# Second rows of the expert stage scaled by ScalarE and summed by GpSimd, and the second norm's vector loaded per group

## The chip, the cores and the metric

One core of one Trainium2 chip runs the whole program. The metric is the device time of a run in microseconds; lower is better. The core has TensorE, VectorE, ScalarE, GpSimd, the queue of SyncE (SP) that issues plain transfers, and 16 DMA engines. GpSimd issues the indirect transfers (gathers).

## The reference

One layer step for 1,024 prompt rows and 64 sample rows (8 sequences of 8) of width 1,024. All of it is float32.

```
xn = rmsnorm(x);  u, q, k, v, f, gate_a, gate_b = split(xn @ w_in)
pool = pooling mixer(u);  attn = forgetting attention(q, k, v, logsigmoid(f))
h  = x + (sigmoid(gate_a) * (pool @ wp) + sigmoid(gate_b) * (attn @ wa)) @ w_out
hn = rmsnorm(h, norm_ffn_g)
q  = hn @ w_query                      # 8 heads, two half keys each
idx, score = the 16 best of 128 x 128 product keys, per head and row
g  = softmax(score)
a  = gelu(sum_d hn[c,d] * peer_u[idx[c,h,k], d])        # first rows
y  = h + sum_{h,k} g * a * peer_v[idx[c,h,k], :]        # second rows
```

So each row picks 128 experts (8 heads x 16), and each pick reads one row of `peer_u` and one of `peer_v`, 4 KB each, at an index that is computed.

## The kernel before

The rows are nine tiles of up to 128 (tile 4 holds the 64 sample rows), in three groups: tiles 0 and 1, tiles 2 to 4, tiles 5 to 8. Within a group the mixers, the merge, `w_out`, the second norm, the queries and the choice of the experts are laid out as slots by `lay_out`, each slot a list of stages. Every engine runs the same list of slots and takes its own part of each stage, so the list is the order of work on every queue.

The expert stage runs beside all that as a counter of *picks*, n = 0 to 1,087 (128 a tile, 64 for tile 4, where two picks share one gather). `spread` deals the slots of the later groups over the picks (`DUE`), and each engine runs `picks(n)` and then the stages due at n.

Pick n on its way: GpSimd gathers 128 rows of `peer_u` into `ubuf[n % 8]` (line 975), 512 KB in all. VectorE multiplies them with the tile's normed rows and sums to one number a row (`dot`, line 2401). After four picks ScalarE takes the gelu (line 1987) and VectorE multiplies by the softmax weight into `gw` (line 2408). At a later pick number, `VSLOT`, GpSimd gathers the 128 rows of `peer_v` into `vbuf` (line 987, 8 buffers in turn), and they are weighed by one of two engines:

- VectorE: `acc = vbuf * gw + acc` (line 2422).
- TensorE: ScalarE makes a diagonal matrix of the 128 weights (line 1997), TensorE multiplies it with `vbuf` and sums in PSUM, `pY` (line 1717; two matmuls, which the profile shows as four).

At the end of a tile VectorE adds `pY` to `acc` (`rows_done`, line 2434). Tiles 3 and 5 have no second rows gathered. They are done together in a dense pass from pick 712 on: weights as one-hot products (VectorE 2459 and 2462, ScalarE 1958 and 1970, TensorE 1674), and then the whole table `peer_v` read through and multiplied (line 1690).

The planner has three tables with one number per 32 picks: `TAKEN`, how many second rows are weighed there, `OWN`, how many of them by VectorE. GpSimd's queue is in order: at pick n it waits until the dot of pick n-8 is done, gathers `ubuf`, then for each second row of this pick waits until the buffer's last reader is done and gathers `vbuf`.

```
while v < NV and len(VAT.get(n, [])) < 2 and VPICK[v] + LAG <= n and (v + 0.5 < target or latest[v] <= n):
    k = VPICK[v] - START[tile_of(VPICK[v])]
    owed += OWN[n // WIN] / max(1, TAKEN[n // WIN])
    on_dve = k < 4 or (k > 4 and owed >= 0.5)
    owed -= on_dve
    ON_DVE[VPICK[v]], ON_PE[VPICK[v]] = on_dve, not on_dve
```

During two spans of picks (708 to 773 and 904 to 958) the dot reads the normed rows from a copy in PSUM instead of SBUF. The vector `norm_ffn_g` is loaded once at the start into `gf`, broadcast to 128 partitions (512 KB).

Of the kernel before, what the change touches and what calls it, by code (L numbers as in the profile page):

```python
# [22 lines left out]
def build(nc, x_prompt, x_sample, cache_k, cache_v, cache_logf, state_pool, page_table, norm_mix_g, w_in,  # L23
# [216 lines left out]
    def lay_out(g):  # L240
# [168 lines left out]
        for k, i in enumerate(tiles):  # L409
            at = e + ((5, 7)[k] - 3 if k < 2 else (12 + 2 * w if n > 2 else 0) + 4 * (k - 2))  # L410
            put(e - 1 if k < 2 else at - 2, "hx_load", i)
            for pc in range(4):
# [199 lines left out]
    OWN = [0, 0, 3, 9, 14, 4, 22, 6, 4, 15, 21, 7, 21, 20, 18, 13, 13, 15, 8, 0, 0, 2, 2, 0, 4, 16, 23, 8, 0, 0, 10, 8, 13, 8, 7]  # L612
    assert sum(TAKEN) >= NV
# [8 lines left out]
    VAT, VSLOT, ON_DVE, ON_PE = {}, {}, [False] * NPK, [False] * NPK  # L622
    v, target, owed = 0, 0.0, 0.0
# [21 lines left out]
    CPE, CDV = [0], [0]  # L645
    for n in range(NPK):
        CPE.append(CPE[-1] + ON_PE[n])
        CDV.append(CDV[-1] + ON_DVE[n])


    with ExitStack() as top:
# [22 lines left out]
        gf = sb("gf", [P, D])  # L674
# [142 lines left out]
        hnn = R3[:, 0:2 * D].rearrange("p (a n) -> p a n", a=2)  # L817

# [38 lines left out]
        def keys(g):  # L857
# [5 lines left out]
        c_sel, c_hr, c_one, gain_in, ones_out, sk_in, skT_d, skT_c = (  # L863
            sem(x) for x in ("c_sel", "c_hr", "c_one", "gain_in", "ones_out", "sk_in", "skT_d", "skT_c"))
# [6 lines left out]
        gx_in = sem("gx_in")  # L871
# [18 lines left out]
        lt_d, lt_c, g_rows, kt_d, ss_d, sm_d, se_d, sn_d, pT_d, pc_d, so_d, so_c = (  # L890
            sem(x) for x in ("lt_d", "lt_c", "g_rows", "kt_d", "ss_d", "sm_d", "se_d", "sn_d", "pT_d", "pc_d", "so_d", "so_c"))
# [14 lines left out]
        u_used, v_pe, v_dve, gel_d, w_d, dg_d, y_d = (  # L906
            sem(x) for x in ("u_used", "v_pe", "v_dve", "gel_d", "w_d", "dg_d", "y_d"))
# [25 lines left out]
        with nc.Block() as block:  # L933
            @block.gpsimd
            def _(pool):
# [29 lines left out]
                for n in range(NPK + LAG):  # L965
# [13 lines left out]
                    for m in VAT.get(n, ()):  # L979
                        t, v = tile_of(m), CV[m]  # L980
                        if v >= RING:
                            if ON_DVE[VPICK[v - RING]]:
# [7 lines left out]
                        ).then_inc(v_in[v % RING], 16)  # L990

            @block.sync
            def _(sp):
# [12 lines left out]
                def consts_b():  # L1006
                    sp.dma_start(gqk[:, 0, :], q_norm_g.to_broadcast([P, DH])).then_inc(gain_in, 16)
                    sp.dma_start(gqk[:, 1, :], k_norm_g.to_broadcast([P, DH])).then_inc(gain_in, 16)
                    sp.wait_ge(c_one, 1)
# [7 lines left out]
                    sp.dma_start(gf[:], norm_ffn_g.to_broadcast([P, D])).then_inc(gain_in, 16)  # L1017
# [188 lines left out]

                def h_store(i):
# [65 lines left out]
                def picks(n):  # L1273
                    for t in range(NT + 1):
# [4 lines left out]
                        if t in AO and n == VEND[t] + 3:  # L1279
# [16 lines left out]
            def _(pe):  # L1296
# [432 lines left out]
            def _(act):  # L1729
# [243 lines left out]
                def picks(n):  # L1973
# [38 lines left out]
            def _(dve):  # L2012
# [53 lines left out]
                def qk_nm(g, j, i):  # L2066
# [235 lines left out]
                def h_nm(i):  # L2302
# [3 lines left out]
                    dve.wait_ge(gain_in, 128)  # L2306
# [61 lines left out]
                def fin_b(t, e, w):  # L2368
# [56 lines left out]
                def rows_done(t):  # L2425
# [7 lines left out]
                    dve.wait_ge(v_dve, CDV[ENDS[t]])  # L2433
                    dve.tensor_tensor(a, pY[0:rows].rearrange("p a n -> p (a n)"), a, ALU.add).then_inc(y_d, 1)
# [50 lines left out]
                dve.memset(R4[:, 0:SEQ], 1.0).then_inc(c_one, 1)  # L2485
# [43 lines left out]
```

## Time and profile before

| | |
|---|---|
| median of 3 runs | 3598.8 us (3595.45 to 3605.01) |
| profiled execution: span from first to last instruction | 3525.3 us |
| its own time | the page gives the span alone |
| busy: TensorE / VectorE / ScalarE / GpSimd | 3075.5 / 2608.8 / 931.3 / 2245.0 us |
| second rows: VectorE / TensorE | 313 / 519 |
| moved | 1261.64 MB, mean 358 GB/s |

The runs' time has launch and end around the span. Busy time of an engine counts its instructions; issue of transfers, waits and register work are not in it. Matmul records overlap, so their busy time is not their pace.

### The profile page before, as it was taken

Reading aid. Unit: us, or ns where it says so; the run is one execution under the profiler, and the core shown is the slowest. Engines: PE = TensorE matmul, PEld = TensorE weight load, DVE = VectorE, ACT = ScalarE, POOL = GpSimd, SP = SyncE. Lnnn points to the kernel's source line nnn. Section 1 sums busy time; section 2 is a strip of 40 time slices with the busy share of each in tenths; the row PEclk is TensorE's granted clock in tenths of the full one; section 3 lists DMA queues with packets and bytes.
Section 4 is the critical chain, followed back from the end, with each engine's and each line's share of the span. In section 5 each row is a group of like instructions: output and inputs, shape, how many; then the busy total and the mean of one; then the engine's idle time right before and its main releaser. Section 6 shows DMA issues by size and latency. Waiting matters only on the chain.

```text
span 3525.3 us, 32998 instructions
## 1 busy us (share of the span) xinstructions
PE 3075.5 (87%) x9102; PEld 1566.2 (44%) x9102; DVE 2608.8 (74%) x6263; ACT 931.3 (26%) x2285; POOL 2245.0 (64%) x1942
## 2 busy tenths in 40 slices
PE   7897797899988898977999896559998799999998
PEld 4665344467645343433444331125543345644333
DVE  2217877697769888878898899879966768964555
ACT  2112332422223432154222231116510114620000
POOL 0006643577646767888876667777777766777775
PEclk9898798767999999998999998869999899999999
DMA  6349986799999999999999999999999999999999
GB/s 156 101 144 371 380 283 219 272 397 364 403 329 386 384 396 338 382 348 353 390 376 407 399 380 372 380 373 408 383 409 409 409 409 409 396 396 409 409 409 377
DMA packets 426301, 1261.64 MB, mean 358 GB/s; under 512 B 61064, under 2 KB 106792, under 8 KB 426107
## 3 DMA queue, kind: packets, MB, share of 16 engines
q0 software_dynamic: 276480, 1006.76, 74.0%
q1 hardware_dynamic: 141701, 247.01, 20.4%
q10 hardware_dynamic: 7936, 5.77, 0.5%
q8 instruction: 74, 1.21, 0.1%
q14 instruction: 110, 0.89, 0.1%
HBM read 1230.09 MB, written 29.29 MB: 357 GB/s over the span
## 4 chain that ended last, share of the span: by engine, by line
PE 46%; DMA 15%; POOL 11%; DVE 9%; issue 6%; SPq 2%; ACT 2%; ACTq 0%; DVEq 0%; POOLq 0%
PE pY L1717 15%; DMA vbuf<-in_peer_v_dram,idx 8%; POOL ubuf L975 7%; PE pb L1690 7%; PE pb L1585 6%; POOL vbuf L987 5%; PE pb L1339 3%; PE pb L1603 3%; DVE ubuf L2401 3%; PE pb L1674 3%; PE pb L1631 2%; DMA ubuf<-in_peer_u_dram,idx 2%; PE pb L1442 1%; PE pb L1558 1%; DVE acc L2422 1%
## 5 line engine op out<-in xcount | busy, mean ns | idle before, releaser
L975 POOL DMA_INDIRECT ubuf<-in_peer_u_dram,idx x1088 | 1277.7, 1174 | 874.0 <-DVE idx L2385 296.7
L2401 DVE CUSTOM_DVE_ANT_0 ubuf<-ubuf,hnf 128x1024 f32<-128x1024 f32 x967 | 1168.0, 1221 | 319.4 <-DMA ubuf<-in_peer_u_dram,idx 314.4
L1717 PE MATMUL pY<-vbuf,dg 128*128 128x512 f32 (+1 forms) x2076 | 1058.1, 641 | 226.5 <-DMA vbuf<-in_peer_v_dram,idx 152.4
L987 POOL DMA_INDIRECT vbuf<-in_peer_v_dram,idx x832 | 964.2, 1159 | 390.4 <-issue 202.2
L1717 PEld LDWEIGHTS pY<-vbuf,dg 128*128 128x128 f32 (+1 forms) x2076 | 379.4, 195 | 719.9 <-issue 470.5
L1690 PE MATMUL pb<-R 128*128 128x512 f32 x1024 | 463.8, 598 | 1.0 <-ACT R L1970 1.0
L2422 DVE SCALAR_TENSOR_TENSOR acc<-vbuf,gw,acc 128x1024 f32<-128x1024 f32 x313 | 401.8, 1284 | 45.2 <-DMA vbuf<-in_peer_v_dram,idx 41.3
L1585 PE MATMUL pb<-R 128*128 128x256 f32 (+2 forms) x1152 | 364.4, 477 | 7.6 <-DMA R<-in_w_in_dram 5.6
L1987 ACT ACTIVATE gel<-dots 128x4 f32<-128x4 f32 x272 | 55.4, 204 | 988.3 <-DVE dots L2401 987.1
L1690 PEld LDWEIGHTS pb<-R 128*128 128x128 f32 x1024 | 196.8, 193 | 248.1 <-issue 248.1
L1585 PEld LDWEIGHTS pb<-R 128*128 128x128 f32 x1152 | 222.6, 194 | 145.9 <-issue 95.0
L1997 ACT ACTIVATE dg<-ident,gw 128x128 f32<-128x128 f32 (+1 forms) x519 | 190.5, 384 | 352.9 <-DVE gw L2408 300.1
L1631 PE MATMUL pb<-R 128*128 128x256 f32 (+2 forms) x768 | 250.2, 482 | 9.7 <-DMA R<-in_w_query_dram 9.0
L1339 PE MATMUL pb<-R 128*128 128x512 f32 (+1 forms) x432 | 195.7, 599 | 11.1 <-DVE R L2042 11.1
L1631 PEld LDWEIGHTS pb<-R 128*128 128x128 f32 x768 | 149.1, 197 | 102.2 <-issue 68.3
L1674 PEld LDWEIGHTS pb<-R 128*128 128x128 f32 x1024 | 129.3, 192 | 71.8 <-ACT R L1958 43.5
L2401 DVE CUSTOM_DVE_ANT_0 ubuf<-ubuf,pb 128x1024 f32<-128x1024 f32 x121 | 146.5, 1211 | 10.9 <-DMA ubuf<-in_peer_u_dram,idx 10.9
L1958 ACT ACTIVATE R<-R 128x64 f32<-128x64 f32 x512 | 134.7, 336 | 11.9 <-DVE R L2462 11.7
L1674 PE MATMUL pb<-R 128*128 128x64 f32 x1024 | 135.0, 275 | 2.9 <-ACT R L1958 2.4
L1987 ACT ACT_TABLE_LOAD x106 | 136.0, 1283 | 2.1 <-issue 0.2
L1603 PE MATMUL pb<-R 128*128 128x512 f32 (+1 forms) x288 | 129.1, 610 | 4.4 <-DVE R L2285 4.0
L1339 PEld LDWEIGHTS pb<-R 128*128 128x128 f32 (+1 forms) x432 | 78.1, 186 | 107.1 <-issue 94.3
(260 smaller groups left out, 2745.1 us busy)
## 6 DMA issues: line engine op xcount, KB each, us to landing
R<-in_peer_v_dram SPq DMA_DIRECT2D x128, 512.0 KB, 6.8
R<-in_w_in_dram SPq DMA_DIRECT2D x12, 2048.0 KB, 19.5
R<-in_w_in_dram SPq DMA_DIRECT2D x24, 1024.0 KB, 12.1
R<-in_w_query_dram SPq DMA_DIRECT2D x24, 1024.0 KB, 17.3
ubuf<-in_peer_u_dram,idx POOLq DMA_INDIRECT x1088, 10.0
vbuf<-in_peer_v_dram,idx POOLq DMA_INDIRECT x832, 11.2
R<-in_w_out_dram SPq DMA_DIRECT2D x12, 1024.0 KB, 9.9
R<-in_x_prompt_dram SPq DMA_DIRECT2D x16, 512.0 KB, 7.9
```

What stands on the lines that cost most here:

```text
L975: pool.indirect_dma_start(out=ubuf[:, n % RING, :], out_offset=None, in_=peer_u[0], in_offset=bass.IndirectOffsetOnAxis(ap=idx[:, t % NI, ...
L987: pool.indirect_dma_start(out=vbuf[:, v % RING, :], out_offset=None, in_=peer_v[0], in_offset=bass.IndirectOffsetOnAxis(ap=idx[:, t % NI, ...
L1339: ins = pe.matmul(pb[0:rows, 2 + o % 3, :], xnT(g)[:, c, cols(i)], wr[j % 2][:, c, :], start=(c == 0), stop=(c == KD - 1))
L1585: ins = pe.matmul(pb[:, out % 5, 0:N], w_four(x)[:, d % NG, kk * P:(kk + 1) * P], rhs, start=(d == 0), stop=(d == last))
L1603: ins = pe.matmul(pb[0:rows, b0 + half, :], mixedT(g)[:, c, cols(i)], w_rows(12 + c // 2)[:, c % 2, half * 512:(half + 1) * 512], start=(c ...
L1631: ins = pe.matmul(pb[:, 2 * (e % 2) + c, 0:N_[g]], w_cols(x)[:, d, c * P:(c + 1) * P], hnT(g)[:, d, :], start=(d == 0), stop=(d == KD - 1))
L1674: ins = pe.matmul(pb[:, 4, c:c + NB], oh_a[o % OHR][:, a, :], oh_b[o % OHR][:, a, :], start=True, stop=True)
L1690: ins = pe.matmul(pb[:, 2 * j + c, :], dw[j][:, b % NB, :], vr[u % VRR][:, c * 512:(c + 1) * 512], start=(b % NB == 0), stop=(b % NB == NB ...
L1717: ins = pe.matmul(pY[0:rows, half, :], dg[:, CPE[m] % RDG, 0:rows], vbuf[:, v % RING, half * 512:(half + 1) * 512], start=first, stop=(t ! ...
L1987: act.activation(gel[:, q % 2, :], dots[:, q % 2, :], ACT.Gelu).then_inc(gel_d, 1)
L2401: dve.tensor_tensor_reduce(ubuf[:, n % RING, :], ubuf[:, n % RING, :], hn, 1.0, 0.0, ALU.mult, ALU.add, dots[:, q % 2, n % GRP:n % GRP + 1 ...
L2422: dve.scalar_tensor_tensor(a, vbuf[:, v % RING, :], gw[:, t % NI, k:k + 1], a, ALU.mult, ALU.add).then_inc(v_dve, 1)
```

## The change

A third table, `BY_POOL`, says how many second rows per 32 picks go neither to VectorE nor to TensorE. For each of those ScalarE scales `vbuf` in place by the weights, and GpSimd adds it to a tile of its own, `accp` (the first of a tile is copied). GpSimd does so eight picks after the row's own pick number, or just before its buffer is gathered into again, behind the gathers of that pick. `rows_done` adds `accp` to `acc`. The place for `accp` in SBUF is that of `gf`; the vector is now loaded once per group into a region that the merge has just left (`gf_load`), behind a wait for the group's last merge. Five semaphores are replaced by waits that exist already.

```diff
@@ lay_out
+            if k == 0:
+                put(at + 1, "gf_load", g)
@@ planner
     TAKEN = [18, 15, 15, 14, 14, 4, 22, 8, 34, 30, 42, 33, 21, 35, 29, 13, 13, 19, 28, 16, 16, 8, 18, 37, 22, 32, 32, 50, 26, 30, 36, 28, 30, 24, 20]
     OWN = [0, 0, 3, 9, 14, 4, 22, 6, 4, 15, 21, 7, 21, 20, 18, 13, 13, 15, 8, 0, 0, 2, 2, 0, 4, 16, 23, 8, 0, 0, 10, 8, 13, 8, 7]
+    BY_POOL = [0, 0, 0, 4, 5, 2, 5, 2, 3, 3, 3, 3, 3, 3, 3, 0, 0, 3, 4, 5, 5, 3, 5, 5, 5, 4, 3, 5, 5, 5, 5, 5, 5, 3, 0]
...
-            ON_DVE[VPICK[v]], ON_PE[VPICK[v]] = on_dve, not on_dve
+            owed_p += BY_POOL[n // WIN] / max(1, TAKEN[n // WIN])
+            on_pool = not on_dve and owed_p >= 0.5 and tile_of(VPICK[v]) != S and 4 < k < NPICK - TOPK
+            owed_p -= on_pool
+            ON_DVE[VPICK[v]], ON_POOL[VPICK[v]], ON_PE[VPICK[v]] = on_dve, on_pool, not (on_dve or on_pool)
...
+    POOL_AT = {}
+    for k, m in enumerate(VPICK):
+        if ON_POOL[m]:
+            n = VSLOT[m] + RING
+            POOL_AT.setdefault(min(n, VSLOT[VPICK[k + RING]] - 1) if k + RING < NV else n, []).append(m)
@@ GpSimd
+                def weigh(m):
+                    t, v = tile_of(m), CV[m]
+                    first = CPO[m] == CPO[START[t]]
+                    if first and CPO[m]:
+                        last = max(x for x in GATHERED if CPO[ENDS[x]] > CPO[START[x]] and x < t)
+                        pool.wait_ge(y_d, AO[last] + 1)
+                    elif CPO[m]:
+                        pool.wait_ge(v_pool, CPO[m])
+                    pool.wait_ge(vs_d, CPO[m] + 1)
+                    if first:
+                        pool.tensor_copy(accp[:], vbuf[:, v % RING, :]).then_inc(v_pool, 1)
+                    else:
+                        pool.tensor_tensor(accp[:], vbuf[:, v % RING, :], accp[:], ALU.add).then_inc(v_pool, 1)
...
+                            elif ON_POOL[VPICK[v - RING]]:
+                                pool.wait_ge(v_pool, CPO[VPICK[v - RING]] + 1)
...
+                    for m in POOL_AT.get(n, ()):
+                        weigh(m)
@@ SP
-                    sp.dma_start(gf[:], norm_ffn_g.to_broadcast([P, D])).then_inc(gain_in, 16)
+                def gf_load(g):
+                    sp.wait_ge(mg_d, 16 * (g + 1))
+                    sp.dma_start(gf, norm_ffn_g.to_broadcast([P, D])).then_inc(gf_in, 16)
@@ ScalarE, picks(n)
+                    for m in VAT.get(n - 1, ()):
+                        if ON_POOL[m]:
+                            t, k, v = tile_of(m), m - START[tile_of(m)], CV[m]
+                            act.wait_ge(w_d, m // GRP + 1)
+                            act.wait_ge(v_in[v % RING], 16 * (v // RING + 1))
+                            act.activation(vbuf[:, v % RING, :], vbuf[:, v % RING, :], ACT.Copy,
+                                           scale=gw[:, t % NI, k:k + 1]).then_inc(vs_d, 1)
@@ VectorE, h_nm, fin_b and rows_done
-                    dve.wait_ge(gain_in, 128)
+                    dve.wait_ge(gf_in, 16 * (TG[i] + 1))
...
+                        if CPO[ENDS[t - NI]]:
+                            dve.wait_ge(v_pool, CPO[ENDS[t - NI]])
...
+                    if CPO[ENDS[t]] > CPO[START[t]]:
+                        dve.wait_ge(v_pool, CPO[ENDS[t]])
+                        step(dve.tensor_tensor(a, a, accp[0:rows, :], ALU.add))
```

The other lines put `accp` where `gf` was, `gf` at `R4[:, 0:D]`, count the picks of each engine, and replace the waits on `c_one`, `c_hr` and `lt_c` by waits on VectorE's own step counter or on `von_d`.

## Rows read from the trace of the kernel before

**Rows 1.** The page: busy time of the engines, and rate in 40 equal slices.
```profile
PE 3075.5 (87%) x9102; PEld 1566.2 (44%) x9102; DVE 2608.8 (74%) x6263; ACT 931.3 (26%) x2285; POOL 2245.0 (64%) x1942
...
GB/s 156 101 144 371 380 283 219 272 397 364 403 329 386 384 396 338 382 348 353 390 376 407 399 380 372 380 373 408 383 409 409 409 409 409 396 396 409 409 409 377
```

**Rows 2.** The page: the chain that ended last, shares of the span by engine.
```profile
PE 46%; DMA 15%; POOL 11%; DVE 9%; issue 6%; SPq 2%; ACT 2%; ACTq 0%; DVEq 0%; POOLq 0%
```

**Rows 3.** Stretches, line 975 alone: GpSimd's busy us and count, clock, DMA share, GB/s.
```profile
2362.00:2447.00 85.00, 32.30 (x32) 0.97 1.03 408
2447.00:3525.00 1078.00, 379.26 (x336) 0.98 1.02 402
```

**Rows 4.** Stretches: length; busy (count) of PE, PEld, DVE, ACT, POOL; clock, DMA, GB/s.
```profile
571.00:734.00 163.00, 131.22 (x432) 75.45 (x432) 124.24 (x290) 51.88 (x112) 88.52 (x70) 0.72 0.79 275
...
1054.00:1206.00 152.00, 126.64 (x392) 70.05 (x391) 135.22 (x466) 53.61 (x109) 108.00 (x97) 0.93 1.01 376
1206.00:1390.00 184.00, 172.31 (x437) 76.25 (x435) 159.09 (x374) 61.31 (x120) 118.57 (x105) 0.98 1.00 374
1390.00:1490.00 100.00, 91.27 (x240) 42.19 (x241) 89.79 (x191) 13.25 (x42) 79.87 (x67) 0.95 1.03 375
...
1576.00:1685.00 109.00, 88.67 (x219) 36.04 (x218) 91.40 (x209) 45.68 (x83) 88.68 (x67) 0.86 0.99 354
...
2362.00:2447.00 85.00, 83.85 (x377) 51.15 (x376) 77.61 (x193) 50.30 (x178) 63.59 (x64) 0.97 1.03 408
2447.00:2687.00 240.00, 233.85 (x747) 118.41 (x748) 187.62 (x458) 75.52 (x258) 176.72 (x161) 1.00 1.02 399
2687.00:3139.00 452.00, 416.79 (x1325) 211.37 (x1324) 349.51 (x780) 138.99 (x471) 320.40 (x289) 0.97 1.02 404
3139.00:3525.00 386.00, 355.99 (x806) 151.51 (x804) 195.18 (x299) 33.15 (x109) 260.87 (x230) 0.99 1.01 402
```

**Rows 5.** Line 975's durations (ns, min/median/max), and a held gather in time (us).
```profile
L975 POOL DMA_INDIRECT ubuf<-in_peer_u_dram,idx x1088: 932/939/9212, 284.8 to 3487.8; - x182
...
2382.00 1.89 POOL L975 DMA_INDIRECT ubuf<-in_peer_u_dram,idx  x1 [0.30 <-issue]
2382.06 0.68 DVE L2459 TENSOR_TENSOR R<-iota,R 128x512 f32<-128x512 f32 x1
```

**Rows 6.** The chain by line, from 2362 and from 1576, with a piece of each.
```profile
by line: PE pY L1717 43.6%; DMA ubuf<-in_peer_u_dram,idx 28.5%; PE pb L1674 23.7%; ACT R L1958 4.9%; DVE ubuf L2401 2.9%; issue 1.9%; ACT L1987 1.5%; PE pb L1650 1.0%; DVE i L2326 0.7%; DVE i L2319 0.7%; DVE R L2459 0.7%; DVE eq L2320 0.6%;
...
2405.07 1.77 PE pY L1717 x4
...
by line: POOL vbuf L987 39.8%; POOL ubuf L975 30.1%; issue 22.2%; DMA vbuf<-in_peer_v_dram,idx 14.7%
...
1604.50 5.26 POOL ubuf L975
```

**Rows 7.** Groups by shape: count, busy us, mean ns, idle before.
```profile
L975 POOL DMA_INDIRECT ubuf<-in_peer_u_dram,idx x1088 | 1277.7, 1174 | 874.0 <-DVE idx L2385 296.7 <-issue 291.1 <-DVE dots L2401 286.3
L2401 DVE CUSTOM_DVE_ANT_0 ubuf<-ubuf,hnf 128x1024 f32<-128x1024 f32 x967 | 1168.0, 1221 | 319.4 <-DMA ubuf<-in_peer_u_dram,idx 314.4
...
L1997 ACT ACTIVATE dg<-ident,gw 128x128 f32<-128x128 f32 x464 | 173.7, 390 | 351.9 <-DVE gw L2408 300.1 <-PE pY L1717 50.3 <-issue 0.9
...
L1970 ACT ACTIVATE R<-pb 128x512 f32<-128x512 f32 x64 | 38.2, 597 | 127.2 <-PE pb L1674 127.2
```

**Rows 8.** Groups by shape, GpSimd: its select on 128 and on 8 columns.
```profile
L945 POOL TENSOR_SCALAR_AFFINE_SELECT ident<-ident 128x128 f32<-128x128 f32 x1 | 0.3, 288 | 0.2 <-POOL causalT L942 0.2
...
L948 POOL TENSOR_SCALAR_AFFINE_SELECT causal<-causal 8x8 bf16<-8x8 bf16 x1 | 0.2, 182 | 0.0
```

**Rows 9.** DMA issues: KB each, median us from issue to landing.
```profile
ubuf<-in_peer_u_dram,idx POOLq DMA_INDIRECT x1088, 10.0
...
hnf<-hn_scratch SPq DMA_DIRECT2D x8, 512.0 KB, 9.7
```

**Rows 10.** The chain from 960: the output matmuls of the second group.
```profile
965.09 27.75 PE pb L1603 x64
```

More of the change, by code:

```diff
@@ L621, in build @@
         latest[v] = bound
-    VAT, VSLOT, ON_DVE, ON_PE = {}, {}, [False] * NPK, [False] * NPK
-    v, target, owed = 0, 0.0, 0.0
+    VAT, VSLOT, ON_DVE, ON_PE, ON_POOL = {}, {}, [False] * NPK, [False] * NPK, [False] * NPK
+    v, target, owed, owed_p = 0, 0.0, 0.0, 0.0
     for n in range(NPK + LAG):
@@ L673, in build @@
         gx = sb("gx", [P, KD])
-        gf = sb("gf", [P, D])
+        accp = sb("accp", [P, D])
         wf = sb("wf", [P, KD, H])
@@ L817, in build @@
         hnn = R3[:, 0:2 * D].rearrange("p (a n) -> p a n", a=2)
+        gf = R4[:, 0:D]
         qTp = R4[:, 0:2048].rearrange("p (a c t) -> p a c t", a=2, c=2)
@@ L860, in build @@
         skb = [pb[:, 5, :], pY[:, 0, :], pY[:, 1, :], pb[:, 5, :]]
-        c_sel, c_hr, c_one, gain_in, ones_out, sk_in, skT_d, skT_c = (
-            sem(x) for x in ("c_sel", "c_hr", "c_one", "gain_in", "ones_out", "sk_in", "skT_d", "skT_c"))
+        c_sel, gain_in, ones_out, sk_in, skT_d, skT_c = (
+            sem(x) for x in ("c_sel", "gain_in", "ones_out", "sk_in", "skT_d", "skT_c"))
         dve_s, act_s = sem("dve_s"), sem("act_s")
@@ L889, in build @@
         vc_in = [sem("vc_in0"), sem("vc_in1")]
-        lt_d, lt_c, g_rows, kt_d, ss_d, sm_d, se_d, sn_d, pT_d, pc_d, so_d, so_c = (
-            sem(x) for x in ("lt_d", "lt_c", "g_rows", "kt_d", "ss_d", "sm_d", "se_d", "sn_d", "pT_d", "pc_d", "so_d", "so_c"))
+        lt_d, g_rows, kt_d, ss_d, sm_d, se_d, sn_d, pT_d, pc_d, so_d, so_c = (
+            sem(x) for x in ("lt_d", "g_rows", "kt_d", "ss_d", "sm_d", "se_d", "sn_d", "pT_d", "pc_d", "so_d", "so_c"))
         kt_c = [sem("kt_c0"), sem("kt_c1")]
@@ L905, in build @@
         v_in = [sem(f"v_in{k}") for k in range(RING)]
-        u_used, v_pe, v_dve, gel_d, w_d, dg_d, y_d = (
-            sem(x) for x in ("u_used", "v_pe", "v_dve", "gel_d", "w_d", "dg_d", "y_d"))
+        u_used, v_pe, v_dve, v_pool, vs_d, gel_d, w_d, dg_d, y_d = (
+            sem(x) for x in ("u_used", "v_pe", "v_dve", "v_pool", "vs_d", "gel_d", "w_d", "dg_d", "y_d"))
         hnf_in = [sem("hnf_in0"), sem("hnf_in1")]
@@ L963, in _ @@
                           allow_small_or_imprecise_dtypes=True).then_inc(c_sel, 1)
-                for n in range(NPK + LAG):
+                def weigh(m):
[11 more added lines that the diff above has]
+                        pool.tensor_tensor(accp[:], vbuf[:, v % RING, :], accp[:], ALU.add).then_inc(v_pool, 1)
+                for n in range(NPK + LAG + RING):
                     if n < NPK:
@@ L1355, in f_mm @@
                     pe.wait_ge(qkc_d, OQ[g, 1, LAST[g]] + 1)
-                    pe.wait_ge(gain_in, 128)
+                    pe.wait_ge(gain_in, 112)
                     for c in range(KD):
@@ L1492, in lb @@
                     if gg == 0:
-                        pe.wait_ge(c_hr, 2)
+                        pe.wait_ge(von_d, 1)
                         pe.wait_ge(mx_d, SCN[g])
@@ L2049, in v_ones @@
                         dve.wait_ge(c_sel, 18)
-                        dve.reciprocal(rcnt[:], rcnt[:]).then_inc(c_hr, 1)
-                        dve.tensor_copy(head_rows[:], same_head[:, :, 0:1].to_broadcast([H, H, DH])).then_inc(c_hr, 1)
+                        step(dve.reciprocal(rcnt[:], rcnt[:]))
+                        step(dve.tensor_copy(head_rows[:], same_head[:, :, 0:1].to_broadcast([H, H, DH])))
                     dve.wait_ge(x_sqd, LAST[g] + 1)
@@ L2233, in s_gate @@
                     dve.wait_ge(lt_d, b + 1)
-                    dve.tensor_copy(lfr[:, 0:PAST], pb[0:H, 4, :]).then_inc(lt_c, 1)
-                    dve.wait_ge(lt_c, b + 1)
+                    step(dve.tensor_copy(lfr[:, 0:PAST], pb[0:H, 4, :]))
                     step(dve.tensor_copy(lfr[:, PAST:ALLK], lfs[:, b * DSEQ:(b + 1) * DSEQ]))
@@ L2483, in picks @@
                             rows_done(t)
-                dve.memset(R4[:, 0:SEQ], 1.0).then_inc(c_one, 1)
+                step(dve.memset(R4[:, 0:SEQ], 1.0))
                 step(dve.memset(i16[:, :, 0:1], 0))
```

15 lines of the change are left out of this document (7 added, 8 removed).

## The prediction

> **What bounds the kernel now.** I read the page's shares first. TensorE leads, and in the page's last third the bytes stand at one figure, 409 GB/s, in eight of thirteen slices [rows 1]. The chain that ended last is TensorE's by under a half, with the DMA, GpSimd and VectorE behind it [rows 2]. That invites moving weighs off TensorE. The second view is the stretches, cut at pick slots: the n-th gather of line 975 is slot n, so 2447 us is slot 752 (the 336 gathers behind it are the last of 1,088) and 2362 us is slot 720 [rows 3]; the other cuts are counted alike. Here [rows 4] the reader is to see two limits beside TensorE.
>
> First the DMA engines. From 1054 us on their share is 0.99 to 1.03, and no row passes 409 GB/s [rows 1, 4]. The bytes stay, so a faster engine gains there only up to that rate: 240 us x 10/409 = 6 us in the stretch from 2447, 452 x 5/409 = 6 from 2687, 386 x 7/409 = 7 from 3139.
>
> Second GpSimd's own queue. A gather costs its instruction and then 0.30 us of issue [rows 5]. So from 2362 to 2447 the 64 gathers fill 63.6 + 64 x 0.30 = 83 of 85 us; from 1390 to 1490 they fill 100 of 100, and from 1576 to 1685 109 of 109, where the chain is GpSimd's [rows 6]. From 2447 it is 225 of 240, from 2687 407 of 452, from 3139 330 of 386. The page's 64% [rows 1] leaves the issue out.
>
> **What moves.** The planner's rule, worked out with the new table, gives GpSimd 118 picks (the title's 116 is near enough). They do not lie as the table has them: `owed_p` also grows at slots where no pick may be taken (all of tile 4, and where VectorE has every pick), and the debt is paid at the next tile's start. So 27 adds stand at slots 722 to 748, one in each, and one at 750: 28 in the stretch from 2362. Thirteen of tile 1's stand at 284 to 297. By stretch: 4 from 571, 17 from 1054, 4 from 1206, 3 from 1390, 6 from 1576, 13 from 2447, 17 from 2687, 20 from 3139; the other 6 lie between.
>
> *Removed from TensorE*: 118 weighs of four matmul records, each 1.77 us where TensorE is the chain [rows 6]: 209 us of a queue that is the chain for under a half of the span.
>
> *Added to ScalarE*: a scale of 128x1024 for a diagonal of 128x128. The diagonal takes 390 ns, a copy of 128x512 597 [rows 7]; by that slope (0.54 ns a column) it is 0.87 us, by twice the larger 1.2. I take 1.15, the diagonal being the nearer operation: +0.76 x 118 = 90 us. In the fullest stretch ScalarE goes from 50 to 71 of 85 us [rows 4]. The scale stands some seven slots ahead of its add, which covers it; without that cover each add would start up to 1.15 us later.
>
> *Added to GpSimd*: 112 adds of two tensors and 6 copies, 128x1024. No such row exists. GpSimd's select takes 288 ns for 128 columns and 182 for 8 [rows 8]: 0.88 ns a column, so 1.08 us for 1,024 columns and one input. With two inputs read together that is the lower bound, one after the other 2.16. A gather takes 0.94 us as a rule, and 1.89 where VectorE's operations on two inputs of SBUF stand beside it [rows 5]; its mean is 1.17 [rows 7], so 0.24 of hold. At the least, then, 1.08 + 0.24 = 1.3; at the most 2.16 and a whole dot of VectorE's, 1.22 [rows 7]: 3.4. I take 2.16 + 0.24 = 2.4, since a row with one input already runs a column at a time. Nothing at all, or less, is excluded: the queue is one, and the gathers stand in it. (The Trainium skill, "GPSIMD Engine Reference", section 3.1, measures an add of 2,048 columns at 4,497 ns; half of that, 2.25 us, is an estimate from that page, which would make the sum below some 12 us smaller. No row here shows it.)
>
> Behind an add every later gather waits, and VectorE's dots behind those. The add's wait for ScalarE costs little: the next gather waits for the dot of the slot that the scale follows.
>
> **The sum**, adds at 2.4 us against the free time of each stretch [rows 4]:
> - From 2362: 28 x 2.4 = 67, 2 free. GpSimd's lead absorbs some once: 8 slots of 2.66 us are 21 us, of which a gather in flight takes 10 [rows 9], so 10 to spare. +55. A slot then costs two gathers and an add, 2.5 + 2.4 = 4.9 us for 2.66. TensorE's relief is worth nothing here, as GpSimd is the one waited for; and the rate falls below its 408, which is not made good later, at the ceiling.
> - From 2447: 13 x 2.4 = 31, 15 free, the lead spent: +13.
> - From 2687 and 3139: 41 and 48 against 45 and 56 free, but unevenly placed: +8.
> - From 1576: 6 x 2.4 = 14, none free. Part of this fill is single gathers of over 5 us [rows 6], which a pause may shorten: +6.
> - From 1054 and 1390: 41 against 15 free and a lead of 10, and 7 against none. TensorE's relief (17 weighs, 30 us, of which the ceiling lets 152 x 33/409 = 12 through) takes most of it back: +6.
> - From 571 and 1206, where GpSimd has room: 8 weighs freed, 14 us, somewhat over half of it on the chain: -8.
> - The rest: six more adds of 1.2 us on VectorE, the last of them at the very end: +2. The vector's load, 0.5 MB once before, comes three times: 1 MB at 409 GB/s is 2.6 us, less a quieter start: +2. It waits for the last merge, as do the 64 output matmuls, which take 27.75 us until the norm comes [rows 10]; a load of its size lands in 9.7 [rows 9]. Behind it in SP's queue stand the stores of the normed rows, which come later still. If it took 20 us longer, the norm would be some 2 us late in each group. The merged semaphores cost nothing: each waits for an earlier step of the same queue.
>
> Together +84. The profiled span was 3525.3 us and the runs' median 3598.8; the 73.5 between lie around the span and stay. 3598.8 + 84 = 3683. At 1.3 us an add the terms are 24, 2, 0, 3, -4, -8, 4: +21, 3620. At 3.4: 83, 29, 28, 20, 36, -8, 4: +192, 3791.
>
> **Rivals.**
> 1. *GpSimd's queue becomes the bound*, chiefly in the burst: 3683 (3640 to 3740). For it the full stretches; against it that the price is bounded and not shown. Chance 0.50.
> 2. *VectorE and GpSimd hold each other up*, so that an add costs 3.4 us: 3791. For it the 1.89 us gather; against it that the median gather is not held [rows 5], and that the dots of the burst read one input from PSUM. Chance 0.18. (The Trainium skill, same page, section 8, says that GpSimd shares its SBUF interfaces with VectorE and contends with instructions of two SBUF inputs; by it this case holds outside the burst. The held gather agrees in kind.)
> 3. *The add is cheap*, 1.3 us or less, and only the burst shows: 3600 to 3620. Chance 0.18.
> 4. *TensorE's relief decides*, and the time falls. The weighs freed and the ceiling allow 8 + 12 + 7 + 5 + 3 + 6 + 6 + 7 = 54 us over the stretches; with the burst's 24 and the rest's 4 against it, 26 remain: 3573. It decides only if an add is near 1.3 us and the full stretches are the DMA engines pushing back, so that a pause loses nothing. The gather of 5.26 us speaks for that, the mean of 0.99 from 2362 on against it. Chance 0.14.
>
> A measurement of this kernel tells some 0.3% (11 us) from no change. Faster by that: rival 4 and a little more, 0.15. Within it: the lower half of rival 3, 0.10. Slower: 0.75. The range from 3585 to 3790 leaves out most of rival 4 and the upper part of 2, two in ten. The likeliest case alone has 3640 to 3740.
>
> **What would show it.** GpSimd's adds of 128x1024 at 1.3 to 3.4 us, mean near 2.4. Slots 720 to 751, counted by line 975, in some 140 us for 85, at a rate well under 400 GB/s and with the chain there on GpSimd. Some 472 records fewer at TensorE's weigh. From 2687 on still 400 GB/s or more. It is wrong if the burst takes under 110 us, or if the stretches before 1781 get shorter by over 20 us together.

## The result, and the profile after

The changed kernel takes 3751.8 us (median of 4 runs, 3739.4 to 3770.6) where the kernel before takes 3597.1 beside it: a ratio of 1.044, with a 95% interval of 1.041 to 1.047. Slower, by 155 us; the forecast was 3683, in a range of 3585 to 3790.

One number has to be put right before the traces are compared. The profiled execution of the changed kernel has a span of 3737.6 us and a time of 3739.4: only 1.8 us lie around a span, not 73.5. So the profiled execution of before (span 3525.3) was shorter than any timed one (the shortest of all runs of before took 3573). The run `gf_only` below is the kernel before in all but the norm's vector and the semaphores, at a usual time (span 3598.1), and stands as "before" wherever stretches are compared.

The page of the changed kernel, busy time and rate (it answers to [rows 1]):

```profile
PE 3000.0 (80%) x8630; PEld 1546.0 (41%) x8630; DVE 2808.9 (75%) x6269; ACT 1020.5 (27%) x2285; POOL 2546.3 (68%) x2060
...
GB/s 144 109 182 385 334 278 225 318 365 393 370 369 298 307 370 361 336 325 328 375 380 392 395 365 356 356 298 244 301 382 409 409 409 395 321 374 400 400 389 367
```

Beside the page of before, TensorE has 75 us less to do, GpSimd 301 more, and VectorE 200 more, although VectorE got only six new instructions. Its groups by shape say where that comes from (the columns are those of [rows 7]):

```profile
L991 POOL TENSOR_TENSOR accp<-vbuf,accp 128x1024 f32<-128x1024 f32 x112 | 270.0, 2410 | 52.6 <-ACT vbuf L2029 49.0 <-issue 1.7
L2029 ACT ACTIVATE vbuf<-vbuf,gw 128x1024 f32<-128x1024 f32 x118 | 133.6, 1137 | 56.7 <-DMA vbuf<-in_peer_v_dram,idx 40.3 <-DVE gw L2449 14.8 <-issue 1.5
L2442 DVE CUSTOM_DVE_ANT_0 ubuf<-ubuf,hnf 128x1024 f32<-128x1024 f32 x967 | 1243.8, 1300 | 306.5 <-DMA ubuf<-in_peer_u_dram,idx 283.0 <-issue 15.8 <-ACT gel L2022 1.3
L2442 DVE CUSTOM_DVE_ANT_0 ubuf<-ubuf,pb 128x1024 f32<-128x1024 f32 x121 | 146.6, 1212 | 6.4 <-DMA ubuf<-in_peer_u_dram,idx 4.7 <-issue 1.6
L2503 DVE TENSOR_TENSOR R<-iota,R 128x512 f32<-128x512 f32 x128 | 116.4, 909 | 51.6 <-remote 31.2 <-PE pb L1709 10.7 <-issue 9.2
```

The add takes 2.41 us (2.4 forecast), the scale 1.137 (1.15). The dot that reads the rows from SBUF went from 1221 to 1300 ns in the mean, the one that reads them from PSUM stayed at 1212. In time (start, length in us), three adds and what VectorE was at:

```profile
1193.67 3.56 DVE L2442 CUSTOM_DVE_ANT_0 ubuf<-ubuf,hnf 128x1024 f32<-128x1024 f32 x1
1193.77 2.36 POOL L991 TENSOR_TENSOR accp<-vbuf,accp 128x1024 f32<-128x1024 f32 x1
...
2482.44 2.75 DVE L2506 TENSOR_TENSOR R<-iota,R 128x256 f32<-128x256 f32 x1
2482.53 2.36 POOL L991 TENSOR_TENSOR accp<-vbuf,accp 128x1024 f32<-128x1024 f32 x1
...
2487.19 1.21 DVE L2442 CUSTOM_DVE_ANT_0 ubuf<-ubuf,pb 128x1024 f32<-128x1024 f32 x1
2487.76 2.36 POOL L991 TENSOR_TENSOR accp<-vbuf,accp 128x1024 f32<-128x1024 f32 x1
```

A dot of 1.22 us takes 3.56 and a comparison of 0.42 takes 2.75. Each held dot of the trace ends 1.08 or 1.09 us behind the end of an add, wherever in the add it began, and the longest takes 4.00: the operation stands until the add has ended and then does nearly all of its own work. The third pair is a dot with one input in PSUM: neither it nor the add is longer. In the mean the add is hardly longer for what it meets, but 22 of the 112 take 2.50 to 3.11 us, and each of these ends 2.20 to 2.22 us behind the end of an operation of VectorE: it waited in its turn.

Where the time went, by stretches of the changed kernel (columns of [rows 4]). The first two rows are slots 256 to 303 and 304 to 351, the third 416 to 447, and the last four 720 to 751, 752 to 831, 832 to 975 and 976 to the end:

```profile
1057.50:1258.10 200.60, 127.31 (x371) 71.31 (x369) 176.75 (x499) 74.22 (x125) 157.00 (x115) 0.80 0.87 305
1258.10:1434.50 176.40, 152.63 (x368) 66.90 (x368) 154.33 (x348) 54.76 (x103) 129.96 (x109) 0.93 0.98 363
1628.90:1755.30 126.40, 89.39 (x204) 35.20 (x205) 100.02 (x209) 50.30 (x85) 97.58 (x74) 0.78 0.89 308
2451.20:2600.30 149.10, 82.87 (x328) 67.33 (x328) 140.96 (x230) 82.41 (x210) 132.28 (x93) 0.58 0.72 241
2600.30:2871.50 271.20, 228.49 (x642) 114.35 (x643) 201.30 (x432) 78.00 (x225) 211.12 (x174) 0.90 0.95 360
2871.50:3338.60 467.10, 397.57 (x1236) 206.28 (x1235) 371.05 (x770) 150.66 (x465) 363.76 (x305) 0.91 0.99 382
3338.60:3737.60 399.00, 338.23 (x729) 140.20 (x727) 229.72 (x303) 46.85 (x112) 317.49 (x250) 0.96 0.99 390
```

Slots 720 to 751 take 149 us, at 241 GB/s, and the chain there (start, length in us) is GpSimd's, with an add in nearly every slot, some 5.1 us apart:

```profile
by line: POOL accp L991 41.2%; POOL ubuf L1003 21.4%; POOL vbuf L1017 20.0%; issue 10.1%; DMA ubuf<-in_peer_u_dram,idx 3.0%; DVE gw L2449 1.1%; DVE ubuf L2442 0.8%; POOL accp L989 0.7%; DVE i L2358 0.4%; DVE eq L2359 0.4%; DVE v L2362 0.3%;
...
2477.52 2.36 POOL accp L991
2482.53 2.36 POOL accp L991
2487.76 2.36 POOL accp L991
```

That much was forecast. The other large loss was not: slots 256 to 303, 200.6 us where `gf_only` takes 154.8. And the add does wait for its scale (GpSimd's waits: total us, times, longest):

```profile
POOL accp L991 <- ACT vbuf L2029: 49.0, 10, 11.7
POOL accp L989 <- ACT vbuf L2029: 20.2, 3, 9.2
```

### The profile page after: what moved, and what is told of

The parts are those of the page before. It is cut to its first block and busy times, and to the rows that moved or that the text cites. A ratio compares the mean times of both kernels' runs of the same rounds, so it can differ in the third digit from the quotient of the medians.

```text
span 3737.6 us, 32198 instructions
## 1 busy us (share of the span) xinstructions
PE 3000.0 (80%) x8630; PEld 1546.0 (41%) x8630; DVE 2808.9 (75%) x6269; ACT 1020.5 (27%) x2285; POOL 2546.3 (68%) x2060
## 3 DMA queue, kind: packets, MB, share of 16 engines
q8 instruction: 70, 1.15, 0.1%
## 5 line engine op out<-in xcount | busy, mean ns | idle before, releaser
L2442 DVE CUSTOM_DVE_ANT_0 ubuf<-ubuf,hnf 128x1024 f32<-128x1024 f32 x967 | 1243.8, 1300 | 306.5 <-DMA ubuf<-in_peer_u_dram,idx 283.0
L1752 PE MATMUL pY<-vbuf,dg 128*128 128x512 f32 (+1 forms) x1604 | 889.9, 687 | 347.7 <-DMA vbuf<-in_peer_v_dram,idx 232.8
L1752 PEld LDWEIGHTS pY<-vbuf,dg 128*128 128x128 f32 (+1 forms) x1604 | 305.1, 205 | 778.3 <-issue 421.5
L1725 PEld LDWEIGHTS pb<-R 128*128 128x128 f32 x1024 | 199.9, 196 | 256.1 <-issue 251.9
L991 POOL TENSOR_TENSOR accp<-vbuf,accp 128x1024 f32<-128x1024 f32 x112 | 270.0, 2410 | 52.6 <-ACT vbuf L2029 49.0
L1620 PEld LDWEIGHTS pb<-R 128*128 128x128 f32 x1152 | 222.2, 194 | 147.7 <-issue 96.5
L1709 PE MATMUL pb<-R 128*128 128x64 f32 x1024 | 172.7, 326 | 108.3 <-ACT R L1993 98.9
L1709 PEld LDWEIGHTS pb<-R 128*128 128x128 f32 x1024 | 164.4, 239 | 167.8 <-ACT R L1993 123.6
L2039 ACT ACTIVATE dg<-ident,gw 128x128 f32<-128x128 f32 (+1 forms) x401 | 147.3, 382 | 240.3 <-DVE gw L2449 207.8
L1374 PE MATMUL pb<-R 128*128 128x512 f32 (+1 forms) x432 | 199.2, 609 | 8.9 <-DVE R L2084 8.9
L1666 PEld LDWEIGHTS pb<-R 128*128 128x128 f32 x768 | 149.6, 198 | 102.8 <-issue 67.3
L2503 DVE TENSOR_TENSOR R<-iota,R 128x512 f32<-128x512 f32 x128 | 116.4, 909 | 51.6 <-remote 31.2
L2029 ACT ACTIVATE vbuf<-vbuf,gw 128x1024 f32<-128x1024 f32 x118 | 133.6, 1137 | 56.7 <-DMA vbuf<-in_peer_v_dram,idx 40.3
```

What stands on the lines that cost most here:

```text
L991: pool.tensor_tensor(accp[:], vbuf[:, v % RING, :], accp[:], ALU.add).then_inc(v_pool, 1)
L1374: ins = pe.matmul(pb[0:rows, 2 + o % 3, :], xnT(g)[:, c, cols(i)], wr[j % 2][:, c, :], start=(c == 0), stop=(c == KD - 1))
L1620: ins = pe.matmul(pb[:, out % 5, 0:N], w_four(x)[:, d % NG, kk * P:(kk + 1) * P], rhs, start=(d == 0), stop=(d == last))
L1666: ins = pe.matmul(pb[:, 2 * (e % 2) + c, 0:N_[g]], w_cols(x)[:, d, c * P:(c + 1) * P], hnT(g)[:, d, :], start=(d == 0), stop=(d == KD - 1))
L1709: ins = pe.matmul(pb[:, 4, c:c + NB], oh_a[o % OHR][:, a, :], oh_b[o % OHR][:, a, :], start=True, stop=True)
L1725: ins = pe.matmul(pb[:, 2 * j + c, :], dw[j][:, b % NB, :], vr[u % VRR][:, c * 512:(c + 1) * 512], start=(b % NB == 0), stop=(b % NB == NB ...
```

## The experiments

Two theories are set against each other. Theory Q, the forecast's: an add costs the time that it takes in GpSimd's queue. Theory V: it costs through VectorE, which it holds up. Each ratio is to runs of the kernel before on the same chip, with its 95% interval.

**The sum left out (`relief`).**

```diff
-                    if first:
-                        pool.tensor_copy(accp[:], vbuf[:, v % RING, :]).then_inc(v_pool, 1)
-                    else:
-                        pool.tensor_tensor(accp[:], vbuf[:, v % RING, :], accp[:], ALU.add).then_inc(v_pool, 1)
+                    pool.memset(accp[:] if first else accp[:, 0:8], 0.0).then_inc(v_pool, 1)
```

> The sum is left out: ScalarE still scales the 118 rows, but GpSimd only clears 8 columns of its tile in place of each add (1,024 for the first of a tile), so the 118 rows are missing from the output. Theory Q (GpSimd's queue: an add costs 2.4 us of a queue that is full) and theory V (the hold: while an add runs, VectorE's operations on SBUF wait, 196 us in all) agree here, that the whole loss goes: TensorE's relief alone remains. Both expect 3545 to 3600 us; the ceiling on the gain that I worked out before was 54 us. If it stays over 3650, ScalarE's scale or the waits for it are a cost that neither names.

3650.3 us, 1.012 (1.007 to 1.017). A miss for both: 52 us stay with no add at all. GpSimd now waits 143 us for ScalarE:

```profile
POOL accp L988 <- ACT vbuf L2026: 143.4, 35, 10.8
```

**A pause of GpSimd in place of the add (`pause`).** In place of the same four lines:

```diff
+                    for j in range(16):
+                        ins = pool.memset(accp[:, 64 * j:64 * j + 64], 0.0)
+                    ins.then_inc(v_pool, 1)
```

> In place of each add GpSimd clears its tile in 16 pieces of 64 columns (141 ns each by the row of a clear of 64 columns, so 2.3 us in all, nearly what the add takes), and reads nothing; the 118 rows are missing from the output. GpSimd's queue is as full as with the adds, but a clear has no input that could hold VectorE. Theory Q: as the changed kernel, 3700 to 3750 us, and the burst (slots 720 to 751) again in 140 us or more. Theory V: most of the loss goes, 3620 us or less, and VectorE's mean for a dot from SBUF falls from 1300 back to about 1221 ns.

3684.2 us, 1.024 (1.018 to 1.029). VectorE's dot is back at 1221 ns, so a clear does not hold it. Neither theory's number was hit, and the pause was too short to tell: one record took 166 ns, but the records overlap, and 16 clears took 1.47 us from first start to last end. Two longer pauses follow below.

**VectorE weighs the 118 rows (`by_vector`).**

```diff
-            ON_DVE[VPICK[v]], ON_POOL[VPICK[v]], ON_PE[VPICK[v]] = on_dve, on_pool, not (on_dve or on_pool)
+            ON_DVE[VPICK[v]], ON_PE[VPICK[v]] = on_dve or on_pool, not (on_dve or on_pool)
```

> The same 118 rows are weighed by VectorE (1.28 us each, 151 us in all) in place of ScalarE and GpSimd; the output is whole. Theory Q: GpSimd's queue is as free as before, so the time falls to 3560 to 3620 us. Theory V: VectorE carries 151 us where the holds gave it 196, so about three quarters of the loss stays: 3690 us or more. Whichever it is, under 3752 means that GpSimd's sums cost more than VectorE's own would have.

3631.1 us, 1.008 (1.005 to 1.010): 11 us above what Q allowed, and 59 under V. So it speaks against V: 151 us more of weighing on VectorE cost 0.75%, some 27 us, not 90 or more. VectorE alone does, at a sixth of the loss, what ScalarE and GpSimd do together.

**The debt capped (`no_debt`).**

```diff
-            owed_p += BY_POOL[n // WIN] / max(1, TAKEN[n // WIN])
+            owed_p = min(1.0, owed_p + BY_POOL[n // WIN] / max(1, TAKEN[n // WIN]))
```

> The debt of the planner's rule is capped at one pick, so that no bunches are paid off: 78 adds in place of 118, 8 in place of 28 at slots 720 to 751 and 4 in place of 17 at slots 256 to 303, the other stretches nearly alike; TensorE weighs the other 40 again. Theory Q: the burst gives back 20 x 2.4 = 48 us and slots 256 to 303 some 30, so about 3675 us. Theory V: 78 of 118 holds remain, so 2/3 of the loss of 155: about 3700 us. A third theory, that only the bunches cost anything: 3600 us or less.

3672.2 us, 1.020 (1.016 to 1.025), as Q had it (3675; V had 3700). Without 40 of the adds, 33 of them from the two bunches, the kernel is 80 us faster, 2 us for each; the 78 that are left, with their scales, stand for 73 us, under 1 each.

**Everything but the picks (`gf_only`).** `BY_POOL` all zeros.

> The third table is all zeros: no row goes to GpSimd, and what is left of the change is the load of the norm's vector once per group and the replaced semaphores; the output is whole. My prediction had +2 us for it, so within 0.3% of before. A rival: the vector comes late behind the merge and the norm with it, +20 us or more. Its profile also tells how far the profile of before (3525 us, under every timed run of it) is an ordinary one.

3594.3 us, 0.999 (0.996 to 1.001). The vector and the semaphores cost nothing that shows, and the span of 3598.1 tells that the profile of before was an unusually short execution: its slots 720 to 783 took 176 us, here 202.

**Nobody weighs the 118 rows (`drop`).** As `relief`, ScalarE's scale removed as well, and

```diff
-                    pool.wait_ge(vs_d, CPO[m] + 1)
+                    pool.wait_ge(v_in[v % RING], 16 * (v // RING + 1))
```

> The 118 rows are gathered and weighed by nobody: no scale on ScalarE, and GpSimd, when the add would come, waits for the row's landing and clears 8 columns; the rows are missing from the output. Theory S (the scale costs by its place in ScalarE's queue: GpSimd waits for it, and the dense pass waits behind it, which made the kernel without sums 3650): without it TensorE's relief is left, 3545 to 3590 us. Theory R (TensorE's relief is a loss: it idles, and its granted clock, 0.874 there for 0.920, slows the rest): as without sums, 3640 us or more.

3616.5 us, 1.005 (1.003 to 1.008). Between the two theories, and the sharpest run of the study: with 118 weighs taken off TensorE and given to nobody, the kernel is not faster. (GpSimd's own part of it, waiting for the landings, is 3 us in all, and VectorE still has the six adds at the tiles' ends.) So with the rows gathered where they are, there was nothing for another engine to gain by taking these weighs over. That is as far as leaving work out can tell: it does not prove that no other choice of picks gains. From `drop` to `relief` the scale costs 0.7%.

**The sum without the scale (`raw_add`).** `weigh` as changed, waiting on `v_in` as in `drop`; ScalarE's part removed.

> GpSimd adds the 118 rows unscaled, waiting for their landing alone; ScalarE does nothing for them, so the weights are missing from these rows. Theory S: the scale's 52 us go, and the sum's own cost stays: about 3700 us. If the scale's cost is hidden once the adds are there (both wait in the same places), it stays at 3740 us or more. If scale and sum only cost together (GpSimd's lead is eaten by both), it falls under 3660.

3726.9 us, 1.036 (1.033 to 1.040): with the adds there, the scale costs 0.8%, much as without them. In size, then, scale and sum add up; in place they do not. Slots 832 to 975 take 474 us in `drop` and 504 in `relief`, but 467 in `raw_add` and 467 in the changed kernel (`pause_full` below, with the scale and no adds, takes 489). Why the scale costs there only when there are no adds stays open.

**A longer pause (`pause_long`), and one as long as an add (`pause_full`).** 32 clears of 32 columns, and 39 of 26.

> The 16 clears took 1.47 us from first start to last end, not the 2.3 I had reckoned, so that run had only 61% of an add's time in it. Here 32 clears of 32 columns stand in place of each add; at the 87 ns a step of the 16 that would be 2.8 us, at 70 ns 2.2; the measured length decides. Nothing is read, and the 118 rows are missing from the output. Theory Q (the queue's time alone): 3740 us or more. Theory V (queue and hold both cost): the 34 us that the shorter clears cost over the kernel without sums grow with the length, 34 x 2.4/1.47 = 56, so 3650 + 56 = 3706 us, and the 46 us from there to 3752 are the hold.

The pause was 2.03 us long and gave 3717.3 us, 1.033 (1.030 to 1.037): between the two theories' numbers (3740 and 3706).

> 39 clears in place of each add, 38 of 26 columns and one of 36. The 16 took 1.47 us from first start to last end and the 32 2.03, at 61 ns a step; 39 should take 2.4 us, the length of an add, reading nothing. The 118 rows are missing from the output. Theory Q (the time in GpSimd's queue is nearly all): within 15 us of the changed kernel, 3735 to 3755 us; the step from 1.47 to 2.03 us cost 33 us, so 0.4 more may cost 22. Theory V (hold and queue): the hold's own part stays away; at the slope of the first step, 28 us per us of pause, 3727 us or less, and VectorE's mean for a dot from SBUF at 1221 ns.

```profile
L989 POOL MEMSET accp<- 128x26 f32 x4484 | 256.3, 133 | 103.9 <-ACT vbuf L2028 98.6 <-issue 5.0
...
L2441 DVE CUSTOM_DVE_ANT_0 ubuf<-ubuf,hnf 128x1024 f32<-128x1024 f32 x967 | 1169.3, 1221 | 389.5 <-DMA ubuf<-in_peer_u_dram,idx 322.0 <-issue 56.6 <-DMA hnf<-hn_scratch 3.6
```

3731.8 us, 1.037 (1.034 to 1.040), with pauses of 2.27 us (118 of them 268 us, the adds and copies 279) and the dot at 1221 ns, so VectorE is not held: 77 dots ran beside clears, none longer than 1.25 us. The time lies between the two theories' numbers, 3 us under Q's and 5 above V's, so the number alone decides nothing. The steps do: of the 4.4%, 2.5 come with a GpSimd that is only busy (from `relief` to here), and what the adds have beyond that, the hold and 11 us of length, is 0.7% (each interval is 0.3% either way).

**The add in eight pieces (`pieces`).**

```diff
+                        for j in range(8):
+                            c = slice(128 * j, 128 * j + 128)
+                            ins = pool.tensor_tensor(accp[:, c], vbuf[:, v % RING, c], accp[:, c], ALU.add)
+                        ins.then_inc(v_pool, 1)
```

> The changed kernel with each add cut into eight adds of 128 columns; the output is whole. Theory V: VectorE's operations get in between the pieces, so that none is held for much over 0.3 us; if GpSimd's time stays near 2.4 us an add, about 3700 us. Rival: each piece must in its turn wait for an operation of VectorE's, so an add takes 4 us and more of GpSimd's queue: 3780 us or more. Theory Q, with a time of an add that only has the pieces' own starts on top (0.1 us each): 3770 us.

3923.0 us, 1.091 (1.087 to 1.095): what the rival said, and worse. An eighth of the add would be 0.30 us; a piece shows 0.63 in the mean, and eight of them 4.8 from first start to last end.

```profile
L993 POOL TENSOR_TENSOR accp<-vbuf,accp 128x128 f32<-128x128 f32 x896 | 533.7, 628 | 48.8 <-ACT vbuf L2032 43.5 <-issue 3.4
```

Some 1.0 us of the 2.4 more is the pieces' own: the 194 that meet no instruction of VectorE take 0.44 to 0.47 us, and the median piece starts 0.41 us behind the one before, so eight come to 3.3 us where most whole adds take 2.36. The other 1.4 is waiting: 205 of the 896 pieces are longer than 0.6 us, and 202 of these end 0.30 to 0.32 us behind the end of an operation of VectorE. Nor is VectorE let in between the pieces: its longest dot takes 4.17 us, not the little over 0.3 of hold that V expected.

**TensorE kept busy (`drop_busy`).** As `drop`, but TensorE multiplies a tile of zeros (`accp`, cleared once) wherever it weighed one of the 118 rows:

```diff
+                        elif ON_POOL[m]:
+                            for half in range(2):
+                                pe.matmul(pY[:, half, :], accp[:, 0:P], mixw[:].rearrange("p g n -> p (g n)"),
+                                          start=False, stop=False)
```

> As with the rows weighed by nobody, but where TensorE weighed one of the 118, it now multiplies a tile of zeros with a constant tile of 512 columns, twice, into the same sums: as many matmul records as before, none of which waits for a landing. The 118 rows stay missing from the output. Theory R (the freed weighs gave nothing because the granted clock fell where they were taken away, 0.93 to 0.53 in slots 720 to 751): the clock there comes back to 0.9 or so, and the time falls from 3616 to 3590 us or less. Rival: the clock is a by-product, TensorE was not what those stretches wait for: the clock may return, the time stays at 3616 or rises by the work put back.

3606.9 us, 1.003 (1.000 to 1.005). Slots 720 to 751 in `gf_only`, `drop` and `drop_busy` (columns of [rows 4]), one kernel each:

```profile
2392.20:2492.90 100.70, 86.86 (x376) 53.12 (x374) 77.60 (x193) 49.90 (x177) 62.49 (x64) 0.93 0.95 355
```

```profile
2374.10:2480.00 105.90, 60.86 (x262) 55.49 (x261) 77.03 (x191) 41.53 (x149) 67.14 (x93) 0.53 0.92 341
```

```profile
2393.70:2508.30 114.60, 90.03 (x379) 55.10 (x377) 79.63 (x197) 44.28 (x159) 67.62 (x93) 0.87 0.88 325
```

The clock does fall where TensorE has less to do, from 0.93 to 0.53 (near the lower of its two levels, 1.2 GHz) with 61 us busy for 87, and comes back to 0.87 with the work. But the stretch is not shorter for it, and the whole is not clearly so: the intervals of `drop` and `drop_busy` overlap. So theory R, that the lower clock costs what the freed weighs gain, is not shown.

**ScalarE scales a tile of its own (`scale_own`).**

```diff
-                            act.wait_ge(v_in[v % RING], 16 * (v // RING + 1))
-                            act.activation(vbuf[:, v % RING, :], vbuf[:, v % RING, :], ACT.Copy,
+                            act.activation(accp[:], accp[:], ACT.Copy,
```

> As without sums (3650 us), but ScalarE scales a tile of its own, 128x1024 in place, so that it no longer waits for the row's landing; GpSimd does that, eight picks later. It still waits for ScalarE's scale. The 118 rows and the six adds at the tiles' ends are left out. Theory S1 (ScalarE's wait for landings, 45 us in 16 waits, holds up what stands behind it): 3620 us, as with the rows weighed by nobody. Theory S2 (the 134 us of ScalarE's time, and GpSimd's wait for it, 143 us in 35 waits): 3640 us or more.

3630.9 us, 1.010 (1.006 to 1.013), between `drop` and `relief`, whose intervals both overlap it. How the scale's 0.7% divides between ScalarE's time and its wait for landings stays open.

## Why the prediction was right in kind and short in size

Four steps from the kernel before to the changed one, by the ratios: TensorE's relief +0.5% (`drop`), ScalarE's scale +0.7% (to `relief`), GpSimd's time +2.5% (to `pause_full`), the hold with the last 11 us of adds +0.7% (to the changed kernel). The forecast had a gain for the first, nothing for the second, a loss for the third, and the fourth "within the add's 2.4 us". The steps are differences of whole runs; by stretch the changed kernel does not divide so, as slots 832 to 975 showed. By stretch, in us:

| slots | forecast | `gf_only` to changed | `gf_only`, `drop`, `relief`, `pause_full`, changed |
|---|---|---|---|
| 720 to 751 | +55 | +48 | 101, 106, 110, 145, 149 |
| 752 to 831 | +13 | +23 | 248, 247, 254, 272, 271 |
| 832 to 1087 | +8 | +9 | 857, 864, 895, 882, 866 |
| 416 to 447 | +6 | +17 | 109, 113, 119, 122, 126 |
| 256 to 303, 352 to 383 | +6 | +48 | 259, 258, 263, 302, 306 |
| 96 to 144, 304 to 351 | -8 | -3 | 345, 336, 346, 340, 342 |
| the rest | +4 | -3 | |
| all | +84 | +139 | |

The columns are single executions, so steps of some 10 us in them mean little; their 139 us stand beside 155 in the medians.

The measured time lies in the stated range, but partly by luck: the range's upper end of 3790 stood for adds of some 3.4 us, and the add took 2.41. The missing half came from terms that were put too small, as follows.

- *The add's price*: 2.41 us for 2.4, which is closer than its two terms. The sum had 2.16 us of the add's own and 0.24 of hold; the 90 adds that wait for nothing take 2.34 to 2.38, and the waits of the others add 0.05 in the mean. The row with one input, at a column's pace, was the right nearest row. (The Trainium skill, "GPSIMD Engine Reference", section 3.1: half of its 4,497 ns for 2,048 columns is an estimate of 2.25 us; the shortest 128x1024 add here shows 2.34.)
- *The burst*: right in place, chain and rate (32 slots in 149 us, 140 forecast; 5.1 us from add to add for 4.9; 241 GB/s).
- *Slots 256 to 303*: the step that failed. "From 1054 and 1390: 41 against 15 free and a lead of 10 ... TensorE's relief takes most of it back: +6." Nothing was taken back (`drop` takes 155 us there, as `gf_only` does), and most of the free time was not where the adds stand. Fourteen of the 17 stand from slot 284 on, thirteen of them where the prediction itself had counted them. GpSimd's idle time lies ahead of them. Of its 17 us of waits over 0.6 us in the trace of before, 13 end by slot 283 and 4 stand at slots 296 and 299 (start, length, and in brackets the wait):

```profile
1140.48 0.94 POOL L987 DMA_INDIRECT vbuf<-in_peer_v_dram,idx  x1 [3.50 <-DVE acc L2422]
1146.84 1.68 POOL L987 DMA_INDIRECT vbuf<-in_peer_v_dram,idx  x1 [4.19 <-DVE acc L2422]
1182.86 0.94 POOL L975 DMA_INDIRECT ubuf<-in_peer_u_dram,idx  x1 [3.08 <-DVE dots L2401]
```

  In the changed kernel the waits ahead are still there, as the adds behind them cannot use them:

```profile
1145.09 1.68 POOL L1017 DMA_INDIRECT vbuf<-in_peer_v_dram,idx  x1 [2.17 <-DVE acc L2463]
1152.02 0.94 POOL L1017 DMA_INDIRECT vbuf<-in_peer_v_dram,idx  x1 [4.02 <-DVE acc L2463]
1158.39 1.68 POOL L1017 DMA_INDIRECT vbuf<-in_peer_v_dram,idx  x1 [4.19 <-DVE acc L2463]
```

  The last of them ends at slot 283. Slots 280 to 303 alone went from 81 us in `gf_only` to 113 in `pause_full` and 122 in the changed kernel (columns of [rows 4], one kernel each):

```profile
1129.30:1210.60 81.30, 55.40 (x144) 26.61 (x143) 68.41 (x208) 26.66 (x56) 52.52 (x49) 0.83 1.01 366
```

```profile
1136.80:1249.80 113.00, 53.49 (x139) 26.71 (x137) 89.69 (x237) 47.47 (x74) 86.87 (x594) 0.70 0.86 286
```

```profile
1136.40:1258.10 121.70, 54.83 (x136) 26.93 (x134) 103.93 (x243) 47.34 (x74) 94.31 (x63) 0.69 0.81 270
```

  It was a second burst, and should have been worked out like the first: 14 adds x 2.4 = 34 us, with next to nothing free.
- *TensorE's relief*: -8, and the 30 us that were to offset adds, were worth nothing over the whole kernel (`drop`). Only in slots 304 to 351 does a gain show: 177 us in `drop` and 176 in the changed kernel, for 184 in `gf_only`. TensorE is 87% busy and the longest part of the chain [rows 1, 2], and yet not what the time hangs on. Why `drop` is 0.5% slower than before stays open.
- *The add's wait for ScalarE* "costs little": it cost 0.7%. The argument was that the next gather waits for the dot that the scale follows anyway. But behind that dot ScalarE still has its gelus, its part of the dense pass and a landing to wait for (which of these it is stays open, as `scale_own` left it); GpSimd waited 69 us for it with the adds, 143 without. The cover of seven slots counts from the slot of the row's gather: the add stands eight slots (or fewer, where its buffer is needed) behind that gather, and not behind the row's own pick number.
- *The hold*: I had put 0.24 us of it into the add and none on VectorE. It is the other way round: VectorE's busy time grew by 200 us (some 7 of them its six new adds), the add's by next to nothing. It is what rival 2 described, paid by the other engine, and mostly off the path: some 0.7%. (The Trainium skill, same page, section 8, says that GpSimd shares its SBUF interfaces with VectorE and contends with instructions of two SBUF inputs; the held dots from SBUF and the free ones from PSUM agree.) The dots are 76 of the 200 us; some operations with one input stood too: a copy of 0.18 us in `gf_only` took 2.37.
- *752 to 831 and 416 to 447*: +13 and +6 were 10 and 11 us short. In the first, the prediction's own 31 us of adds against 15 free make 16, not 13. In the second, `drop` has 4 and `relief` 10 of the 17 already, without an add.
- *The 73.5 us "around the span"*: wrong, as told above. It left the forecast's base, the median, as it was, but the free time and the rates were read from an execution that was faster than `gf_only`'s, by 30 us up to slot 720 and by 42 from there on.
- *The vector* (+2, no cost seen in `gf_only`) and *the weigh's records* (2076 to 1604, 472 fewer) came as forecast; "from 2687 on still 400 GB/s or more" did not: 382 and 390.

Of the rivals, the first is what happened, 12 us above its own span of 3640 to 3740; the second is there in kind, but small; the third falls with the 2.41 us and the fourth with `drop`.

## What to carry to other kernels

Before pricing who is to take work over from a busy engine, leave the work out altogether: if the time does not fall, there is hardly anything that moving it could gain. Where work is added to a queue in order, set it slot by slot against the idle time behind it, since free time earlier in the stretch is no use to it, and look for every bunch that a planner's carried-over debt makes. An engine that waits for a second one also waits for all that stands ahead in that one's queue.

## What the runs showed of the hardware

- A GpSimd add of two SBUF tiles (2.34 to 3.11 us) stops VectorE's operations with two inputs in SBUF until it ends: a dot of 1.22 us takes up to 4.00, and each held dot ends 1.08 or 1.09 us behind the add's end. An add that meets such an operation at work waits for it instead (22 of 112 adds, 2.50 us or more). Sixteen of VectorE's dots with one input in PSUM ran beside an add, and none took over 1.22 us. GpSimd's clears hold no dot (at most 1.25 us beside them).
- Cutting the add into eight does not share the time better: 4.8 us for 2.41. A piece of 128 columns alone takes 0.44 us or more, not the 0.30 of an eighth, and 205 of the 896 pieces take over 0.6 us, nearly all of them behind an operation of VectorE.
- GpSimd's clears overlap: 39 of about 26 columns show 133 ns each and take 2.27 us, 58 ns a step, so the sum of their records is no price for a run of them.
